# Moving both branch projections of a hybrid decoder step into the seven-product stage

## The chip, the cores and the metric

The kernel runs on one core of a Trainium2 chip. The metric is device time in microseconds (us) of one execution. TensorE is called PE below (its weight loads PEld), VectorE DVE, ScalarE ACT, GpSimd POOL; SyncE (SP) issues every DMA.

## The reference

One layer works on 2048 prompt tokens and 8 sample tokens, with 1024 channels, in float32:

```
proj = rmsnorm(x) @ w_in                       # q k v i f | o z_m | b c x z_c | g_m g_c
h    = mLSTM(q, k, v, i, f)                    # 4 heads, chunks over the tokens, carried state
h    = headnorm(h) * head_norm_w * sigmoid(o) * silu(z_m)
y_m  = h @ w_proj_m
y_c  = (silu(z_c) * b * conv3(c * x)) @ w_proj_c
mix  = sigmoid(g_m) * y_m + sigmoid(g_c) * y_c
y    = rmsnorm(x + mix @ w_out) * final_norm_w # and the new states C, n, m, conv
```

The two branch projections and the output projection are each 2056 x 1024 x 1024.

## The kernel before, in words

Every product of float32 matrices is made of three passes over numbers split in two: ACT copies a block to a rounded "high" part, DVE subtracts it from the block for the "low" part, and PE adds high x high, high x low and low x high in PSUM. The kernel has four stages, each a block of five engine programs that are tied by semaphores.

**Stage A** (`phase_a`) makes v and the gate inputs for 17 tiles of 128 tokens (the last has 8). A tile is 72 matmuls of 128x344. Tiles 0 and 1 are done together, weight block by weight block, as the blocks arrive; the other tiles follow one by one. PSUM has two sets of three banks, so tile i needs the evacuation (`evac`, by ACT and DVE) of tile i-2. A small matmul (`broadcast`) spreads each token's norm factor, from which DVE makes the normed, transposed x (`norm`, L463) that goes to memory for stage B. At the stage's end DVE and POOL make the first operands of stage B.

**Stage B** (`phase_b`) computes the other input columns by a seven-product scheme (2x2 blocks: contraction halves, two blocks of 128 outputs, two quarters of the tokens). A *pass* takes two quarters of 344 (or 340) tokens; there are three. In a pass the seven sums of x blocks are split once into `OH`/`OL`, and then come 36 *pairs* of output blocks. A pair is seven products of 12 matmuls (84 where the plain way needs 96). For each pair the seven operands of the weights are loaded (in pass 0 from `w_in`, with four sums by DVE and a store to `w_ops_d`; later sums come back from there), and split by ACT (`w_high`) and DVE (`w_low`) one pair ahead, in one set of seven places. After products 1, 2, 3, 5 and 6 DVE adds the product to a partial sum (L1305 to L1316); ACT copies products 0 and 4. The products use four PSUM banks in the order

```python
    BANK = (0, 1, 2, 3, 0, 2, 3)
```

so product 5 needs the addition of product 2, and product 2 of the next pair that of product 5. In the last pair of a pass (the *turn*) the next pass's x operands are split: `x_high` (ACT, L1144) after each product, then `x_low` (DVE, L1295); POOL makes two of the x sums in that pair (L1080, L1086) as soon as a place is free. The first pair of passes 1 and 2 is the last of the pass before again (`resident`), so its weights are neither loaded nor split. In `finish`, a pair's rows get their tanh, products and convolution while the next pair is multiplied. The mLSTM chunks and the sample decode run inside passes 1 and 2.

**Stage C** (`phase_c`) makes both branch projections the plain way: 7 tiles of 294 tokens, 16 output blocks, 8 contraction blocks, three matmuls each of 128x294 (L1968). Its weights are loaded and split at its start, `w_proj_m` being scaled by `head_norm_w`; DVE multiplies each result by 1 + tanh of the gate and adds the branches. During its last tile `w_out` is loaded and split.

**Stage D** (`phase_d`) multiplies by `w_out`, in 17 tiles of 128 tokens with 48 matmuls of 128x512, adds x and normalises.

All DMAs go out from SP in the order written; a DMA that waits for a semaphore holds up those behind it.

Of the kernel before, what the change touches and what calls it, by code (L numbers as in the profile page):

```python
# [28 lines left out]
P = 128  # L29
D = 1024  # L30
# [15 lines left out]
PASSES = [(0, 344), (680, 344), (1368, 340)]  # L46
# [3 lines left out]
TN = 294  # L50
NTC = 7
TP = TN * NTC
# [36 lines left out]
def build(nc, inputs, outputs):  # L89
# [4 lines left out]
    with top:  # L94
# [9 lines left out]
        g.w_ops_d = dram("w_ops_d", NPP, P, 4 * 4 * P)  # L104
        g.qT_d = dram("qT_d", NH, P, TP)
        g.kT_d = dram("kT_d", NH, P, TP)
        g.gate_d = dram("gate_d", KB, P, TP)
        g.hg_d = dram("hg_d", KB, P, TP)
        g.cv_d = dram("cv_d", KB, P, TP)
        g.tm_d = dram("tm_d", KB, P, TP)  # L110
        g.tc_d = dram("tc_d", KB, P, TP)
        g.mix_d = dram("mix_d", KB, P, TP)
# [7 lines left out]
        g.stage_in = {name: [top.enter_context(nc.semaphore(f"{name}_in{j}")) for j in range(2)] for name in ("wc", "mix")}  # L120
        g.mix_out = top.enter_context(nc.semaphore("mix_out"))
# [15 lines left out]
        g.RH = sbuf(nc, top, "RH", [P, KB, T], F32R)  # L137
        g.RL = sbuf(nc, top, "RL", [P, KB, T], F32R)
        g.RHf = g.RH[:, :, :].bitcast(F32)
        phase_c(nc, g)  # L140
# [12 lines left out]
def load_blocks(eng, g, par, c0, c1, signal):  # L153

    w = g.w_in[0].rearrange("(k p) n -> p k n", p=P)
    for j, k0, c in ((0, 0, c0), (4, 4, c0), (2, 0, c1), (5, 4, c1)):
        eng.dma_start(operand(g, par, j), w[:, k0:k0 + 4, bass.ds(c, P)]).then_inc(signal, 16)


def phase_a(nc, g):  # L160
# [45 lines left out]
    def third(i):  # L206

        return isinstance(i, int) and i == 2

    def raw_x(i, par):  # L210
        return g.XS[:, 3:4].rearrange("p s k n -> p (s k n)")[:, 0:D].rearrange("p (k n) -> p k n", k=KB) if third(i) else XT[par]

    def x_parts(i, par):

        if third(i):
# [17 lines left out]
    def over_tiles(eng, body, prepare=lambda: None):  # L233

        body(2, 0)
        with eng.Fori(0, 6) as j:
            body(2 * j + 3, 1)
            body(2 * j + 4, 0)
        body(NT - 2, 1)
# [3 lines left out]
    with nc.Block() as block:  # L243

        @block.sync
        def _(sp):
# [11 lines left out]
            def load_xT(i, par):  # L258
                n = rows(i)
                if not isinstance(i, int) or i > 2:  # L260
                    sp.wait_ge(raw_set, i - 1)
# [24 lines left out]
            load_w(NSTG + 3)  # L286
            load_x(2, 0)
# [3 lines left out]
            for i in range(2, NT):  # L291
# [4 lines left out]
                if rows(i) == P:  # L296
# [10 lines left out]
                if i == 2:  # L307
                    load_blocks(sp, g, 0, COL["q"], COL["k"], w0_in)
                    store(0, 0)
                if i == NT - 1:  # L310
                    sp.wait_ge(squared, NT)
                    load_blocks(sp, g, 1, COL["q"] + P, COL["k"] + P, w0_in)
# [1884 lines left out]
```

## Time and profile before

| | us |
|---|---|
| median of 3 runs | 2371.11 (2369.84 to 2372.47) |
| profiled execution | 2374.47 |
| its span, first to last instruction | 2372.7 |
| stage B's matmuls in that span | 221.94 to 1789.14 |
| stage C's matmuls | 1800.12 to 2168.75 |
| stage D's matmuls | 2173.12 to 2365.75 |

Times in the views count from the first instruction of the span. A matmul's record lasts longer than the distance to the next one, since matmuls overlap; stage times are read from starts.

### The profile page before, as it was taken

What the parts mean: (1) busy time and instruction counts of PE and PEld (TensorE: products, weight loads), DVE (VectorE), ACT (ScalarE), POOL (GpSimd) and SP (SyncE); (2) the same over time, 40 slices, a digit from 0 to 9 for tenths busy, and PEclk for the clock granted to TensorE, in tenths of its full rate; (3) what the DMA queues carried; (4) which work ended last, traced back from release to release, by engine and by line L of the source; (5) the groups of instructions that cost most, each with busy time, mean ns of one, the idle gap of its engine ahead of it and who ended that gap; (6) DMA issues with size and microseconds to landing.
All of it is one profiled execution on the core that took longest, in us unless ns stands there. A gap on an engine that the chain in (4) does not pass through costs nothing. (4 is left out here: it accounts for less than half of the span.)

```text
span 2372.7 us, 40951 instructions
## 1 busy us (share of the span) xinstructions
PE 2319.3 (98%) x14595; PEld 2251.5 (95%) x14595; DVE 1491.8 (63%) x2701; ACT 947.4 (40%) x1717; POOL 86.7 (4%) x86
## 2 busy tenths in 40 slices
PE   7998999999999999999999999999997999999998
PEld 7997999999999999999999999999997999998886
DVE  4436788988875677777676677777754433324333
ACT  4223444444454444555564444555553101002121
POOL 0012000000110000000020000000000000000000
PEclk9999999999999999999999999999999999999999
DMA  6664655455775665656765666566657533443442
GB/s 229 201 217 104 220 183 181 161 173 177 235 221 175 221 201 182 190 177 190 231 199 177 215 201 213 171 188 197 203 158 252 159 102 115 138 145 109 142 135 87
DMA packets 424977, 425.66 MB, mean 179 GB/s; under 512 B 32810, under 2 KB 363690, under 8 KB 424870
## 3 DMA queue, kind: packets, MB, share of 16 engines
q1 hardware_dynamic: 424870, 424.25, 56.6%
q8 instruction: 66, 1.08, 0.2%
q14 instruction: 41, 0.34, 0.0%
HBM read 297.36 MB, written 126.85 MB: 179 GB/s over the span
## 5 line engine op out<-in xcount | busy, mean ns | idle before, releaser
L1637 PE MATMUL b_g<-x_hi,w_hi 128*128 128x344 f32 (+1 forms) x3024 | 984.5, 326 | 12.4 <-DVE rows L1312 5.1
L1637 PE MATMUL b_g<-x_lo,w_hi 128*128 128x344 f32 (+1 forms) x3024 | 966.4, 320 | 0.0
L1637 PE MATMUL b_g<-x_hi,w_lo 128*128 128x344 f32 (+1 forms) x3024 | 965.3, 319 | 0.0
L1637 PEld LDWEIGHTS b_g<-x_hi,w_hi 128*128 128x128 f32 x3024 | 568.3, 188 | 20.5 <-DVE rows L1312 6.5
L1637 PEld LDWEIGHTS b_g<-x_lo,w_hi 128*128 128x128 f32 x3024 | 568.2, 188 | 1.7
L1637 PEld LDWEIGHTS b_g<-x_hi,w_lo 128*128 128x128 f32 x3024 | 568.2, 188 | 0.0
L1134 ACT ACTIVATE w_hi<-w_operands 128x512 fp32r<-128x512 f32 x519 | 323.3, 628 | 269.9 <-PE b_g L1637 259.6
L1274 DVE TENSOR_TENSOR w_lo<-w_operands,w_hi 128x512 fp32r<-128x512 f32 x519 | 353.4, 693 | 1.2
L1968 PE MATMUL c_g<-act_hi,RH 128*128 128x294 f32 x896 | 268.3, 299 | 12.0 <-DVE act_lo L1918 10.8
L1968 PE MATMUL c_g<-act_hi,RL 128*128 128x294 f32 x896 | 268.2, 299 | 0.0
L1968 PE MATMUL c_g<-act_lo,RH 128*128 128x294 f32 x896 | 267.7, 299 | 0.0
L1134 ACT ACTIVATE w_hi<-stages 128x512 fp32r<-128x512 f32 x216 | 134.1, 628 | 137.5 <-PE b_g L1637 117.7
L1968 PEld LDWEIGHTS c_g<-act_hi,RH 128*128 128x128 f32 x896 | 169.7, 189 | 12.6 <-DVE RL L1897 12.5
L1968 PEld LDWEIGHTS c_g<-act_lo,RH 128*128 128x128 f32 x896 | 170.3, 190 | 0.0
L1968 PEld LDWEIGHTS c_g<-act_hi,RL 128*128 128x128 f32 x896 | 169.9, 190 | 0.0
L1274 DVE TENSOR_TENSOR w_lo<-stages,w_hi 128x512 fp32r<-128x512 f32 x216 | 145.4, 683 | 10.9 <-ACT w_hi L1134 10.1
L563 PE MATMUL a_v<-wv_hi,xT_hi 128*128 128x344 f32 (+1 forms) x384 | 125.0, 325 | 12.4 <-DVE wv_lo L476 10.6
L1859 ACT ACTIVATE act_hi<-act_stage 128x2352 fp32r<-128x2352 f32 x13 | 28.2, 2171 | 257.5 <-PE c_g L1968 249.9
L1305 DVE TENSOR_TENSOR part<-part,b_g 128x344 f32<-128x344 f32 (+1 forms) x108 | 55.0, 509 | 114.1 <-PE b_g L1637 113.7
L563 PE MATMUL a_v<-wv_hi,xT_lo 128*128 128x344 f32 (+1 forms) x384 | 123.5, 322 | 0.0
L563 PE MATMUL a_v<-wv_lo,xT_hi 128*128 128x344 f32 (+1 forms) x384 | 123.4, 321 | 0.0
L2158 PE MATMUL d_g<-RH,mix_hi 128*128 128x512 f32 (+1 forms) x272 | 108.9, 401 | 4.2 <-DVE mix_lo L2100 4.2
(274 smaller groups left out, 2580.1 us busy)
## 6 DMA issues: line engine op xcount, KB each, us to landing
w_operands<-w_in SPq DMA_DIRECT2D x282, 256.0 KB, 5.2
stages<-w_ops_d SPq DMA_DIRECT2D x36, 768.0 KB, 5.6
w_operands<-w_ops_d SPq DMA_DIRECT2D x34, 768.0 KB, 4.8
stages<-w_in SPq DMA_DIRECT2D x72, 256.0 KB, 3.8
w_operands<-w_ops_d SPq DMA_DIRECT2D x70, 256.0 KB, 6.4
w_ops_d<-w_operands SPq DMA_DIRECT2D x18, 768.0 KB, 3.4
w_ops_d<-stages SPq DMA_DIRECT2D x18, 768.0 KB, 3.6
w_ops_d<-w_operands SPq DMA_DIRECT2D x36, 256.0 KB, 3.9
```

What stands on the lines that cost most here:

```text
L563: last = nc.tensor.matmul(V[3 * (i % 2) + j][:n, 0:VC], x[:, k, 0:n], w[:, k, j * VC:(j + 1) * VC], start=(k == 0 and m == 0), stop=(k == ...
L1134: nc.scalar.activation(LH[:, j], operand(g, par, j), ACT.Copy).then_inc(w_hi, 1)
L1274: nc.vector.tensor_tensor(LL[:, j], operand(g, par, j), LH[:, j].bitcast(F32), ALU.subtract).then_inc(w_ready, 1)
L1305: nc.vector.tensor_tensor(U2[:, 0:n], P1[:, 0:n], G[1][:, 0:n], ALU.add).then_inc(ev, 1)
L1637: last = nc.tensor.matmul(bank[:, 0:n], w[:, j, k, :], x[:, k, 0:n], start=(j < 4 and k == 0 and m == 0), stop=(k == 3 and m == 2), skip_g ...
L1859: nc.scalar.activation(AH[br][:, :, :], ST[br][:, :, :], ACT.Copy).then_inc(a_hi[br], 1)
L1968: last = nc.tensor.matmul(G[o % NB][:, 0:TN], w[:, k, c0:c0 + P], x[:, k, :], start=(k == 0 and m == 0), stop=(k == KB - 1 and m == 2))
L2158: last = nc.tensor.matmul(G[2 * par + j][:n, :], x[par][:, k, 0:n], w[:, k, j * N:(j + 1) * N], start=(step == 0), stop=(step == 3 * KB - 1))
```

## The change

Stage C is removed. Stage B gets six more passes of four pairs, three over `hg_d` with `w_proj_m` (passes 3 to 5) and three over `cv_d` with `w_proj_c` (6 to 8). Passes 3 and 6 make and store the weight sums as pass 0 does; passes 4 and 7 take the blocks in reverse, so that each later pass begins with a resident pair. The turns into passes 3 and 6 also split the first weights of the new matrix. `finish` multiplies the rows by the gates, and for the second branch adds the first one's rows, read back from `mix_d`. `head_norm_w` moves into the gate of stage B (one more ACT copy per pair of kind `oz`). Stage D loads and splits `w_out` itself, with its first two tiles done together, and its PE program is written out instead of looped. The zero padding of four buffers (four small DMAs) goes. In stage A, PE starts with 16 matmuls on a block of ones; tiles 0 and 1 report separately; their evacuations come before the first `norm`; tile 3 gets a place of its own; and the two x sums at the stage's end move from POOL to DVE.

```diff
-PASSES = [(0, 344), (680, 344), (1368, 340)]
+PASSES = [(0, 344), (680, 344), (1368, 340)] * 3
+NQP = 4
...
             for k in range(1, KB):
                 split(k)
+                if k == 3:
+                    square(0, 0)
                 if k == 4:
-                    square(0, 0)
-                if k == 5:
                     square(1, 1)
             hi(2, 0)
+            evac(0, 0)
+            evac(1, 1)
...
             lo(2, 0)
+            evac(0, 0)
+            evac(1, 1)
             norm(0, 0)
             norm(1, 1)
...
             pe.wait_ge(const_set, 4)
+            for _ in range(16):
+                nc.tensor.matmul(RB[0][:, 0:P], ones[:, :], ones[:, :], start=True, stop=True)
             pe.wait_ge(lo_set, 1)
...
-                    if j == (2 if i < 4 else 0) and i < NT - 1:
+                    if j == (2 if i < NT - 3 else 0) and 2 < i < NT - 1:
                         broadcast(i)
...
-            pool.wait_ge(w_lo, KB + 1)
-            nc.gpsimd.tensor_tensor(a, c, d, ALU.subtract).then_inc(s_set, 1)
...
+            dve.wait_ge(w_lo, KB + 4)
+            nc.vector.tensor_tensor(a, c, d, ALU.subtract).then_inc(s_set, 1)
...
-    BODIES = [dict(qk=2, oz=4, conv=8, gates=4)] + [dict(lead=1, qk=2, oz=4, conv=8, gates=3)] * 2
+    BODIES = [dict(qk=2, oz=4, conv=8, gates=4)] + [dict(lead=1, qk=2, oz=4, conv=8, gates=3)] * 2 + [dict(proj=2)] * 6
...
+    def turning(p, s, i):
+
+        return p < 8 and isinstance(i, int) and s in ("gates", "proj") and i == BODIES[p][s] - 1
...
+            def load_projection(pair, p, i, q):
+
+                branch, n = p // 6, blocks_of(p, i, q)
+                weights = (g.w_proj_m, g.w_proj_c)[branch]
...
+                if fresh(p):
+                    if i:
+                        sp.wait_ge(w_ops_out[q], stored + 32)
+                    load_blocks(sp, g, weights, q, c0, c1, w_raw_in[q])
+                elif resident(p, "proj", i, q):
+                    sp.sem_inc(w_ops_in[q], 80)
+                else:
...
+                    load_operands(weights, NPP + NQP * branch + n, q, c0, c1)
...
+            def load_factors(p, i, q):
...
+                for r in range(2):
+                    o = 2 * blocks_of(p, i, q) + r
+                    loads = [((g.tm_d, g.tc_d)[branch][o], TB[q][r])] + ([(g.mix_d[o], MR[q][r])] if branch else [])
+                    for rows, into in loads:
+                        sp.dma_start(into[:, 0:m], rows[:, c0:c0 + m]).then_inc(t_in[q], 16)
...
-                        nc.scalar.activation(ZT[:, 0:n], ER[:, q, 1, 0:n], ACT.Tanh, scale=0.5).then_inc(z_set, 1)
+                        nc.scalar.activation(ZT[:, 0:n], ER[:, q, 1, 0:n], ACT.Tanh, scale=0.5).then_inc(zt_set, 1)
+                        act.wait_ge(zt_set, 8 * p + 2 * i + q + 1)
+                        nc.scalar.activation(ZT[:, 0:n], ZT[:, 0:n], ACT.Copy, scale=g.hnw[:, sl(2 * i + q)]).then_inc(z_set, 1)
...
             act.sem_inc(h_set, 1)
-            for j in range(2, NOP):
+            for j in range(2, 4):
                 x_high(0, j)
...
-                elif not last_of_pass(p, s, i, q):
+                elif not last_of_pass(p, s, i, q) or p in (2, 5):
                     w_low(j - 1, pair + 1, 1 - q)
...
+                if s == "proj":
+                    if at == 0:
+                        dve.wait_ge(x_free, 2 * pair + 4)
+                        dve.wait_ge(ev, 5 * pair + 10)
+                        dve.wait_ge(t_in[q], tanhs_seen(p, i))
+                    if at < 2:
+                        row = (a, b)[at]
+                        nc.vector.scalar_tensor_tensor(out=row, in0=TB[q][at][:, 0:n], scalar=1.0, in1=row,
+                                                       op0=ALU.add, op1=ALU.mult).then_inc(prod_set, 1)
+                    elif at < 4 and p > 5:
+                        row = (a, b)[at - 2]
+                        dve.wait_ge(prod_set, prods_before(p, i, q) + 2)
+                        nc.vector.tensor_tensor(row, row, MR[q][at - 2][:, 0:n], ALU.add).then_inc(prod_set, 1)
...
-                        if p == 0 and extra != "turn" and j >= 5:
+                        if (fresh(p) and not turning(p, s, i) or p in (2, 5) and turning(p, s, i)) and j >= 5:
                             sums(pair + 2, half + 1, q, j - 5)
...
-def phase_c(nc, g):
...
+        def over_tiles(eng, weights, ahead, finish):
+
+            weights(0)
+            ahead(eng, 0, 0)
+            ahead(eng, 1, 1)
+            for k in range(1, KB):
+                weights(k)
+                if k == 5:
+                    ahead(eng, 2, 0)
...
+            for k in range(KB):
+                pe.wait_ge(w_lo, k + 1)
+                for i in range(2):
+                    pe.wait_ge(m_ready, i + 1)
+                    for j in range(2):
+                        last = product(i, j, k)
```

## Rows read from the trace of the kernel before

**Rows 1.** Page, part 1: busy time, share of the span, instructions.

```profile
PE 2319.3 (98%) x14595; PEld 2251.5 (95%) x14595; DVE 1491.8 (63%) x2701; ACT 947.4 (40%) x1717; POOL 86.7 (4%) x86
```

**Rows 2.** Windows by stage, all engines; the first row names the columns.

```profile
core 0: us, PE busy (x) PEld busy (x) DVE busy (x) ACT busy (x) POOL busy (x), PEclk, DMA share, GB/s
...
10.64:35.79 25.15, 25.15 (x147) 25.15 (x148) 11.24 (x11) 14.18 (x19) 2.04 (x2) 1.00 0.52 202
35.79:41.54 5.75, 0.28 (x3) 0.11 (x2) 5.58 (x22) 0.42 (x1) 0.00 (x0) 0.79 0.37 97
...
221.94:1789.14 1567.20, 1557.57 (x9833) 1538.49 (x9833) 1182.46 (x2162) 788.37 (x1521) 52.24 (x33) 1.00 0.62 193
1789.14:1800.12 10.98, 0.15 (x1) 0.03 (x1) 2.90 (x5) 4.06 (x5) 0.00 (x0) 0.70 0.38 114
1800.12:2168.75 368.63, 367.46 (x2688) 367.06 (x2688) 137.75 (x204) 53.37 (x37) 0.00 (x0) 0.99 0.44 144
2168.75:2173.12 4.37, 0.15 (x2) 0.00 (x1) 2.15 (x3) 2.00 (x2) 0.10 (x1) 0.93 0.52 185
2173.12:2365.75 192.63, 192.63 (x816) 150.43 (x816) 60.89 (x80) 31.85 (x47) 8.70 (x16) 0.98 0.42 131
```

**Rows 3.** Windows of four single pairs of stage B, line L1637 alone (PE, PEld).

```profile
281.49:294.76 13.27, 13.27 (x86) 13.27 (x85) 1.00 0.62 203
...
1256.02:1269.10 13.08, 13.08 (x86) 13.08 (x85) 1.00 0.61 194
708.02:722.47 14.45, 13.76 (x86) 13.20 (x85) 1.00 0.49 153
...
221.94:238.29 16.35, 14.05 (x84) 13.28 (x85) 1.00 0.68 114
```

**Rows 4.** Groups of instructions by line and shape: one of stage C's three.

```profile
L1968 PE MATMUL c_g<-act_hi,RH 128*128 128x294 f32 x896 | 268.3, 299 | 12.0 <-DVE act_lo L1918 10.8 <-DVE RL L1897 1.2
```

**Rows 5.** Timeline of DVE in an ordinary pair: start us, duration us, what.

```profile
299.79 0.86 DVE L1335 SCALAR_TENSOR_TENSOR rows<-z_tanh,rows 128x688 f32<-128x688 f32 x1
...
302.98 1.28 DVE L1274 TENSOR_TENSOR w_lo<-w_operands,w_hi 128x512 fp32r<-128x512 f32 x2
304.19 0.68 DVE L1289 TENSOR_TENSOR w_operands<-w_operands 128x512 f32<-128x512 f32 x1
```

**Rows 6.** Timeline of DVE at the turn from pass 0 to pass 1.

```profile
698.75 0.51 DVE L1305 TENSOR_TENSOR part<-part,b_g 128x344 f32<-128x344 f32 x1 [2.08 <-PE b_g L1637]
699.18 1.59 DVE L1295 TENSOR_TENSOR x_lo<-x_quarters,x_hi 128x1376 fp32r<-128x1376 f32 x1
700.68 0.51 DVE L1308 TENSOR_TENSOR part<-part,b_g 128x344 f32<-128x344 f32 x1
701.11 4.37 DVE L1295 TENSOR_TENSOR x_lo<-x_quarters,x_hi 128x1376 fp32r<-128x1376 f32 x1
...
716.95 0.50 DVE L1305 TENSOR_TENSOR part<-part,b_g 128x344 f32<-128x344 f32 x1
```

**Rows 7.** Timeline of POOL at the same turn.

```profile
700.85 3.17 POOL L1080 TENSOR_TENSOR x_quarters<-x_quarters 128x1376 f32<-128x1376 f32 x1 [67.97 <-DVE x_lo L1295]
```

**Rows 8.** Windows, all engines: a stretch with some of the densest DMA traffic.

```profile
1170.00:1180.00 10.00, 10.00 (x66) 9.85 (x65) 6.60 (x15) 7.83 (x20) 1.01 (x1) 1.00 1.07 373
```

**Rows 9.** Timeline of PE in stage A: two matmuls after a wait.

```profile
41.54 0.63 PE L563 MATMUL a_v<-wv_hi,w_hi 128*128 128x344 f32 x1 [5.47 <-DVE wv_stage L489]
...
207.69 0.33 PE L563 MATMUL a_v<-wv_hi,xT_hi 128*8 128x344 f32 x1 [1.80 <-DVE xT_lo L471]
```

**Rows 10.** Timeline of DVE in stage A.

```profile
35.96 4.22 DVE L463 SCALAR_TENSOR_TENSOR xT_normed<-xT_in,nw_col,a_rstd 128x128 f32<-128x128 f32 x16 [9.50 <-PE a_rstd L556]
```

**Rows 11.** Timeline of ACT at the start of stages B and D.

```profile
221.76 6.32 ACT L1144 ACTIVATE x_hi<-x_quarters 128x1376 fp32r<-128x1376 f32 x5 [1.96 <-PEq L243]
...
2170.75 2.00 ACT L2095 ACTIVATE mix_hi<-stages 128x1024 fp32r<-128x1024 f32 x2 [11.63 <-PEq L1790]
```

**Rows 12.** Timeline of DVE at the start of stage D.

```profile
2171.84 1.23 DVE L2100 TENSOR_TENSOR mix_lo<-stages,mix_hi 128x1024 fp32r<-128x1024 f32 x1 [1.94 <-ACT mix_hi L2095]
```

More of the change, by code:

```diff
@@ L419, in body @@
             def body(i, par):
-                if not third(i):
+                second = isinstance(i, int) and i == 2
+                if not second:
                     hi(i, par)
@@ L429, in body @@
                     diagonal(NT - 1, 0)
-                evac(i - 1, 1 - par)
+                if not second:
+                    evac(i - 1, 1 - par)
             def first_operands():
@@ L504, in body @@
             def body(i, par):
-                if not third(i):
+                second = isinstance(i, int) and i == 2
+                if not aside(i):
                     lo(i, par)
@@ L754, in rows_out @@
     def rows_out(eng, p, s, i, par):
+        if s == "proj":
+            if p == 3 and i == 0:
+                eng.wait_ge(row_out[2][par], 1 + 16 * rows_total(2, par))
+            n = sum(rows_total(o, par) for o in range(3, p))
+            eng.wait_ge(row_out[p][par], 1 + 16 * (n + DMAS[p] * 2 * i))
+            return
         if s == "lead":
@@ L789, in _ @@
         def _(sp):
-            for p in range(3):
+            for p in range(4):
                 for par in range(2):
@@ L1038, in _ @@
             before = None
-            for p in range(3):
+            for p in range(9):
                 for s, lo, hi, extra in SEGMENTS[p]:
@@ L1094, in body @@
                     chunk_rstd(chunk_of(p, s, i))
-                if extra == "turn":
+                if turning(p, s, i):
                     x_sums(p + 1)
@@ L1242, in body @@
                         step(p, s, i, q, j)
-                        if extra == "turn" and q == 1:
+                        if first_pair(p, s, i, q) and j + 4 < NOP:
+                            x_high(0, j + 4)
+                        if turning(p, s, i) and q == 1:
                             x_high(p + 1, j)
@@ L1248, in _ @@
             act.sem_inc(h_set, 1)
[L1249 removed]
+            for j in range(2, 4):
                 x_high(0, j)
[L1251 to L1253 removed]
+            over_segments(act, body)
         @block.vector
@@ L1593, in _ @@
             before = None
-            for p in range(3):
+            for p in range(9):
                 for s, lo, hi, extra in SEGMENTS[p]:
@@ L1605, in _ @@
                     before = (p, s, hi - 1)
+            for j in range(4):
+                finish(*before, 1, j)
         @block.tensor
```

693 lines of the change are left out of this document (285 added, 408 removed).

## The prediction, made before the changed kernel ran

> **What bounds the kernel now.** I read the page first: PE is busy for 98% of the span, DVE for 63%, ACT for 40% [rows 1]. So time goes only where PE gets less to do, or where it waits. The table of windows by stage says where its time lies [rows 2]: 1567 us in stage B, 369 in stage C, 193 in stage D, at a granted clock of 0.98 to 1.00. Between stages PE stands still: 5.75 us in stage A, 10.98 before C, 4.37 before D, and in the first two the granted clock falls to 0.79 and 0.70. Third come the windows of single pairs [rows 3]: an undisturbed pair of 84 matmuls takes 13.27 us with 344 columns and 13.08 with 340, so 0.158 and 0.156 us a matmul. Stage C has 3 x 896 = 2688 matmuls [rows 4] in 368.63 us, 0.137 each. Per column that is 0.459 ns against 0.466: the longer matmul gains little by its length, and what the change saves on PE is the seven products for eight.
>
> **Stage C becomes passes 3 to 8.** What goes is 10.98 + 368.63 = 379.6 us. What comes is 16 pairs of 344 columns and 8 of 340: 16 x 13.27 + 8 x 13.08 = 317.0 us. On PE alone the change is worth 62.6 us.
>
> *Turns.* Six new turns are the largest cost, and rows show one. At the turn from pass 0 to 1, DVE is at work without a break from 698.75 to 716.95 [rows 6]: seven `x_low` of 1.5 us (699.18 to 700.68), five additions of 0.43 (698.75 to 699.18), and twice 2.8 us more, where an `x_low` lasts 4.37 instead of 1.59 while POOL makes an x sum for 3.17 us [rows 7]. Together 10.5 + 2.15 + 5.6 = 18.2 us. Behind this comes the addition of product 2 of the next pair, and product 5 of that pair, which shares its bank, waits for it: from the start of that pair (708.02, [rows 3]) PE reaches product 5 at best after five of seven parts of 13.27 us, at 708.02 + 5 x 1.9 = 717.5; the addition, behind one more addition and a `w_low`, is over at 716.95 + 0.43 + 0.6 + 0.5 = 718.5. That is about the loss in that pair: 14.45 - 13.27 = 1.2 us [rows 3]. So DVE has no slack left at a turn, and I take it that each further us of DVE work ahead of that addition costs PE one us. The prices: 0.605 us for a `w_low` or a sum of weight blocks (302.98 to 304.19 for two), 0.87 for a row product of 688 columns [rows 5].
>
> - Into passes 4 and 5 (first branch): one row product in the turn and two in the next pair come ahead, 2.6 us; the one at the turn's product 0 fits into the 2.08 us in which DVE waits there [rows 6]. 1.2 + 2.6 = 3.8 each.
> - Into 7 and 8 (second branch, two more additions per pair): three and two, 4.4 us; 5.6 each.
> - Into 3: six `w_low` and three sums in the turn, one of each in the next pair, two copies of the final state (0.6 each): 13 x 0.6 = 7.8; 9.0.
> - Into 6: the same without the copies, but with three row products, 6.6 + 2.6 = 9.2; 10.4.
>
> In sum 38.2 us. The lower bound is six turns as before, 7.2 us; the upper I put at 55, if ACT, which splits fourteen operands instead of seven in the two turns with new weights, falls behind too.
>
> *Between turns.* An ordinary pair has on DVE seven `w_low` (4.2), five additions (2.2), two or four row products (1.7 or 3.5) and in passes 3 and 6 four sums (2.4): 8 to 12.3 us of 13.27, so it is hidden. POOL's two early x sums add 5.6 once per pass. ACT has no tanh here, and the extra copy in the pairs of kind `oz` lies under ACT's 40%; it makes DVE's row product 0.8 us later, with 1.9 us to the next product. Both I cost at nothing.
>
> *Transfers.* Pass 6 moves most: raw weights of two pairs 2.1 MB, stored sums 4.2, the next pass's operands 1.8, four factors of 0.35 per pair 5.6, rows 2.8, x quarters 2.8: 19.3 MB in 53.1 us, 364 GB/s, where stage B's mean is 193 at a share of 0.62 [rows 2]. The densest stretches of the trace reach 373 GB/s at a share of 1.07 [rows 8]; at that rate it takes 51.8 us, and the pass is stretched by its turn to 63. I put 3 us down for operands and factors that come late in pass 6, with bounds 0 and 20.
>
> The Trainium skill (DMA: Bandwidth & Descriptors, section Bandwidth) speaks against such passes: it asks for transfers of 1 MiB and more for three quarters of the peak, and gives 341 GB/s at 1 MB; these have 256 to 768 KB. By its 341 GB/s pass 6 would take 57 us, an estimate from that page, and the 3 us would be some 7. The trace shows 373 GB/s with transfers of this size queued behind each other, so it does not bear the rule out here.
>
> New stretch: 317.0 + 38.2 + 3 = 358.2 for 379.6, **21.4 us less**.
>
> **Stage A and the start of B.** (1) Tile 2 waits 5.75 us [rows 2], since DVE stood in `norm` for PE's broadcast and then ran 16 of them for 4.22 us before it evacuated tile 0 [rows 10]. With `evac` ahead of `norm`, and tile 0 reported nine matmuls before tile 1 ends (1.4 us, against about 1.2 for an evacuation), this wait goes: -5.75. (2) The first 144 matmuls take 25.15 us, at 0.158 they would take 22.75: 2.4 us of slow start, at a granted level that rises from 1.2 to 2.4 GHz. The matmuls on ones run before the first weights are there, so they cost nothing if they are done by 10.64; -2.4. (3) After the wait of 5.75 PE starts slowly again (0.63 us for a record, [rows 9]): -2. (4) Tile 16 waits 1.8 us for an `xT_lo` that DVE gets late behind POOL's x sum [rows 9]; both sums go to DVE, after it: -1.8. (5) A new wait: ACT's `hi(3)` is now behind `diagonal(2)`, which hangs on `norm(0)` and `norm(1)` in the middle of tile 2 (4.2 us from matmul 42 on), then POOL's factor, ACT's copy (1.0) and DVE's low part (1.2). That ends about 2.2 us after tile 2: +2.2. Sum -9.8; bounds -13 and +2, where the evacuation still comes late.
>
> Pair 0 of stage B takes 16.35 instead of 13.27 [rows 3]: ACT makes five `x_high` in a row for 6.32 us [rows 11] before it copies product 0. With three of them moved into the pair: -2.5 (bounds 0 and -4). Together **12.3 us less**.
>
> **Stage D.** Its 816 matmuls stay. Its start gets longer than 4.37 us: after the last product come an addition and four row products (0.5 + 3.5), the store's issue and the barrier (0.8), the first weight block's split by ACT and DVE (1.0 + 1.23) and the low part of tile 0 (1.23) [rows 11, 12]: 8.3, +3.9. Tile 1's block is only asked for then; two transfers of 0.5 MB and a split put it some 4 us behind tile 0's first six matmuls, which last 2 us: +2. **6 us more**, bounds 3 and 14.
>
> **Sum.** -21.4 - 12.3 + 6 = -27.7. The profiled execution took 2374.47, so 2346.8; it lies 3.4 us above the median of the runs shown, so against that median I say **2343 us**.
>
> **Rivals.**
> - *Turns stay cheap.* If DVE's added work falls where it now waits, six turns cost 7.2 instead of 38.2: 2343 - 31 = 2312. For it: DVE is busy in only 63% of the span. Against it: no gap on DVE through the whole turn [rows 6].
> - *The second branch is bound by transfers.* At the mean's ratio, 193/0.62 = 311 GB/s, pass 6 takes 62 us and pass 7, with 16.8 MB, 54. If this comes on top of the turns instead of beside them, some 9 + 1 us, and a few more for what queues up: 2355. For it: one queue, in order; against it: rows 8. It is also what the page's rule on small transfers would do.
> - *Stage A gives nothing.* PE's wait moves from tile 2 to tile 3 or 4, whose `norm` now comes late in a tile: 2343 + 10 = 2353.
> - *Slower than before: the factors are late in every pair.* DVE waits for `t_in` in its own order, and all additions stand behind it, so what it loses PE loses. SP issues the factors behind a pair's weights, about 5 us into the pair, and they are wanted one pair later; with 1.8 MB of weights (4.9 us at 373 GB/s) ahead of them, 1 to 3 us are left. It decides from 27.7 / 24 = 1.15 us a pair on; at 1 us in passes 3 to 5 and 2 in passes 6 to 8, 12 + 24 = 36 us, 2379.
>
> **How the numbers follow.** The forecast's case, 2333 to 2353, has 0.45; cheap turns 0.13; transfers 0.17; stage A without gain 0.13; slower 0.08; and 0.04 for several costs that cancel the gain just so. A measurement of this kernel can tell 0.2% (4.7 us). Only the last two cases are not faster: faster 0.88, same 0.04, slower 0.08. The range leaves out the far halves of the cheap turns and of the late factors: 2316 to 2364.
>
> **What would show it.** Pairs inside passes 3 to 8 at 13.27 and 13.08 us, and the pairs after a turn longer by 4 to 10, with the wait put down to DVE additions: else the price of a turn is wrong. DVE waits on DMA of factors inside `finish`: the slower rival. A DMA share near 1 in pass 6, with waits of ACT or DVE for weights: the transfers' rival. In stage A, no wait before tile 2 and one of about 2 us before tile 3. Some 8 us between the last product and stage D. I would be wrong above all if DVE's lag at a turn were not what sets PE's wait there.

## The result, and the profile after

The changed kernel takes 2379.56 us (median of 8 runs, 2374.95 to 2384.67), the kernel before 2371.99 in the same comparison: a ratio of 1.0035, 95% interval 1.0026 to 1.0044. It is slower by 0.35%, where 1.2% faster was forecast, and outside the range of 2316 to 2364. The profiled execution has a span of 2379.9 us, against 2372.7 before.

The page, part 1, of the changed kernel: busy time, share of the span, instructions. PE is busy for 25 us less than before [rows 1], DVE for 197 and ACT for 130 more.

```profile
PE 2294.2 (96%) x13955; PEld 2219.6 (93%) x13955; DVE 1688.6 (71%) x2908; ACT 1077.3 (45%) x1939; POOL 154.5 (6%) x107
```

The windows by stage, in the columns of [rows 2]: stage A with its gap to B, passes 0 to 2, passes 3 to 8, the gap before D, D.

```profile
10.72:217.90 207.18, 199.72 (x1258) 192.91 (x1259) 98.98 (x244) 62.66 (x100) 14.74 (x25) 0.99 0.60 193
217.90:1790.96 1573.06, 1560.89 (x9834) 1539.57 (x9835) 1197.53 (x2167) 818.11 (x1556) 64.52 (x37) 1.00 0.61 194
1790.96:2165.34 374.38, 334.21 (x2018) 327.59 (x2016) 311.42 (x398) 148.65 (x221) 64.84 (x21) 0.96 0.76 253
2165.34:2173.79 8.45, 0.00 (x1) 0.03 (x1) 6.16 (x7) 2.00 (x2) 0.10 (x1) 0.68 0.44 150
2173.79:2373.00 199.21, 192.61 (x816) 152.98 (x816) 69.13 (x87) 40.15 (x55) 8.83 (x16) 0.95 0.46 143
```

Set beside [rows 2], the four places of the forecast read as follows. Each number is a difference of spans, and the sum is that of the two whole spans.

| place | forecast | measured | off by |
|---|---|---|---|
| stage A, and pair 0 of B | -12.3 | -4.0 - 1.0 = -5.0 | +7.3 |
| the rest of passes 0 to 2 | 0 | 1573.06 - 1567.20 + 1.0 = +6.9 | +6.9 |
| passes 3 to 8 for stage C and the gap before it | -21.4 | 374.38 - 379.61 = -5.2 | +16.2 |
| from the last product to the end | +6 | 214.6 - 204.0 = +10.6 | +4.6 |
| sum | -27.7 | 2379.9 - 2372.7 = +7.2 | +34.9 |

So each place missed by some microseconds, all in the same direction, and the new passes by most. Pairs are counted through all passes, so passes 3 to 8 are the pairs 108 to 131, four to a pass. The windows of those behind the turns into passes 3 to 8 (108, 112, 116, 120, 124, 128) and of the third pairs of passes 3 and 6 (110, 122), in order of time:

```profile
1790.96:1812.03 21.07, 13.93 (x86) 13.15 (x85) 20.93 (x28) 8.80 (x13) 0.73 (x1) 1.00 0.39 127
1825.30:1846.25 20.95, 16.74 (x86) 16.22 (x85) 13.15 (x18) 5.00 (x9) 6.59 (x2) 0.84 0.89 285
1860.28:1876.30 16.02, 13.77 (x87) 13.20 (x86) 15.36 (x18) 6.86 (x10) 0.69 (x1) 1.00 0.61 206
1916.81:1934.20 17.39, 15.13 (x87) 14.58 (x86) 15.22 (x18) 6.82 (x10) 0.65 (x1) 0.90 0.61 198
1976.89:1999.07 22.18, 16.28 (x85) 15.50 (x85) 20.61 (x28) 6.82 (x11) 0.00 (x0) 0.84 0.49 163
2012.34:2032.84 20.50, 15.26 (x86) 14.75 (x86) 13.29 (x18) 5.00 (x9) 6.57 (x2) 0.92 0.80 262
2047.64:2064.44 16.80, 13.76 (x86) 13.20 (x85) 16.80 (x20) 6.89 (x10) 0.70 (x1) 1.00 0.90 308
2107.72:2125.90 18.18, 15.14 (x86) 14.59 (x85) 17.58 (x21) 6.82 (x10) 0.66 (x1) 0.91 0.69 237
```

Three things are to be read here. First, pairs after a turn lose 2.7 to 8.9 us against 13.27 and 13.08, with DVE busy nearly throughout, as forecast. Second, pairs 110 and 122 lose 7.7 and 7.2 us although DVE is busy for only 13.2 of 21 us; there the DMA share is 0.80 to 0.89. Third, in five of the eight rows the granted clock is below 1 (0.84 to 0.92) and PE is busy for 15.1 to 16.7 us with the work that takes 13.8 to 13.9 in the other three: its matmuls themselves are slower.

The timeline of PE in pair 110 shows the third point: behind a stop of 2.4 us the matmuls start 0.28 to 0.29 us apart and not 0.16. That is the lower of the two levels, 1.2 GHz.

```profile
1838.25 0.32 PE L1764 MATMUL b_g<-x_hi,w_lo 128*128 128x344 f32 x1
1840.94 0.62 PE L1764 MATMUL b_g<-x_hi,w_hi 128*128 128x344 f32 x1 [2.37 <-DVE part L1418]
1841.37 0.49 PE L1764 MATMUL b_g<-x_lo,w_hi 128*128 128x344 f32 x1
1841.65 0.49 PE L1764 MATMUL b_g<-x_hi,w_lo 128*128 128x344 f32 x1
```

I went through the starts of all 2016 matmuls of passes 3 to 8 in this timeline. What a step from one start to the next has over 0.158 us I counted as a wait where the step is over 0.45 us, and as slow where it lies between 0.2 and 0.45. The waits sum to 44.0 us and the slow steps to 13.0; with 317.0 of undisturbed pairs that makes 374.0. The waits lie for 25.9 us in the six pairs after a turn, for 12.0 in the third pairs 110, 122 and 126, and for 6.1 in the pairs before a turn. At the end of each of them PE waits for an addition of DVE. This is a count and not a price: slow matmuls ahead of a stop that DVE ends are covered by it, so a steady clock would not give back all of the 13.0 (run 2 has a case).

The second point is in the timelines of SP and DVE over the same stretch. SP stores the weight sums of pair 109 at 1814.14, issues the next pass's quarters at 1815.09 and the raw weights of pair 111 behind them, from 1821.73; DVE finds these weights at 1831.59, after 6.87 us:

```profile
1814.14 0.43 SPq L917 DMA_DIRECT2D w_ops_d<-stages  x1
1814.61 0.43 SPq L918 DMA_DIRECT2D w_ops_d<-w_operands  x1
1815.09 4.46 SPq L1029 DMA_DIRECT2D x_quarters<-hg_d  x4
1821.73 0.37 SPq L152 DMA_DIRECT2D stages<-w_proj_m  x1
...
1831.59 0.85 DVE L1391 TENSOR_TENSOR stages<-stages,w_operands 128x512 f32<-128x512 f32 x1 [6.87 <-DMA w_operands<-w_proj_m]
1832.79 3.19 DVE L1384 TENSOR_TENSOR w_lo<-w_operands,w_hi 128x512 fp32r<-128x512 f32 x1
```

Between 1819.55 and 1821.73 SP stands still. Its line 900 makes these loads wait until the store of the sums from the same places has landed, as the waits of SP say (us in all, times, longest us):

```profile
SPq L900 <- DMA w_ops_d<-w_operands: 2.4, 2, 2.1
```

In this stretch, and in the same one of pass 6, the DMA engines are full, by the windows:

```profile
1813.00:1832.00 19.00, 18.16 (x115) 17.88 (x114) 10.72 (x19) 6.00 (x11) 3.17 (x2) 1.00 1.07 382
2000.00:2020.00 20.00, 18.20 (x116) 17.91 (x114) 11.43 (x19) 6.03 (x11) 3.11 (x1) 1.00 1.07 375
```

Late weights are not all of it. Of PE's two stops in each of these pairs (2.00 and 2.53 us in 110, 3.01 and 2.55 in 122) the first ends right behind the late weights. Ahead of the second DVE works without a break, and there a `w_low` takes 3.2 us for 0.68, beside POOL's second early sum. The rows of pass 6:

```profile
2020.01 3.46 POOL L1181 TENSOR_TENSOR x_quarters<-x_quarters 128x1376 f32<-128x1376 f32 x1
2020.83 3.20 DVE L1384 TENSOR_TENSOR w_lo<-w_operands,w_hi 128x512 fp32r<-128x512 f32 x1
```

### The profile page after: what moved, and what is told of

It reads as the page before. It is cut to its first block and busy times, and to the rows that moved or that the text cites. A ratio compares the mean times of both kernels' runs of the same rounds, so it can differ in the third digit from the quotient of the medians.

```text
span 2379.9 us, 40468 instructions
## 1 busy us (share of the span) xinstructions
PE 2294.2 (96%) x13955; PEld 2219.6 (93%) x13955; DVE 1688.6 (71%) x2908; ACT 1077.3 (45%) x1939; POOL 154.5 (6%) x107
## 5 line engine op out<-in xcount | busy, mean ns | idle before, releaser
L1764 PE MATMUL b_g<-x_hi,w_hi 128*128 128x344 f32 (+1 forms) x3696 | 1207.6, 327 | 54.2 <-DVE part L1418 26.4
L1764 PE MATMUL b_g<-x_lo,w_hi 128*128 128x344 f32 (+1 forms) x3696 | 1186.4, 321 | 0.0
L1764 PE MATMUL b_g<-x_hi,w_lo 128*128 128x344 f32 (+1 forms) x3696 | 1185.4, 321 | 0.0
L1764 PEld LDWEIGHTS b_g<-x_hi,w_hi 128*128 128x128 f32 x3696 | 699.4, 189 | 70.8 <-issue 46.2
L1764 PEld LDWEIGHTS b_g<-x_lo,w_hi 128*128 128x128 f32 x3696 | 699.3, 189 | 1.7
L1764 PEld LDWEIGHTS b_g<-x_hi,w_lo 128*128 128x128 f32 x3696 | 699.1, 189 | 0.0
L1424 DVE TENSOR_TENSOR rows<-part,b_g 128x344 f32<-128x344 f32 (+1 forms) x132 | 67.2, 509 | 98.4 <-PE b_g L1764 96.4
L2085 PE MATMUL d_g<-wo_hi,mix_hi 128*128 128x512 f32 (+1 forms) x272 | 109.1, 401 | 15.0 <-DVE mix_lo L2012 11.3
L1405 DVE TENSOR_TENSOR x_lo<-x_quarters,x_hi 128x1376 fp32r<-128x1376 f32 (+1 forms) x61 | 117.0, 1937 | 2.6 <-ACT x_hi L1250 2.6
L1426 DVE TENSOR_TENSOR rows<-part,b_g 128x344 f32<-128x344 f32 (+1 forms) x132 | 67.1, 508 | 66.4 <-PE b_g L1764 65.7
L2085 PE MATMUL d_g<-wo_lo,mix_hi 128*128 128x512 f32 (+1 forms) x272 | 108.5, 399 | 0.0
```

The lines of the kernel that those rows point to most:

```text
L1405: nc.vector.tensor_tensor(OL[j][:, :, 0:n], x_source(p, j), OH[j][:, :, 0:n].bitcast(F32), ALU.subtract).then_inc(r_ready, 1)
L1424: nc.vector.tensor_tensor(ER[:, q, 1, 0:n], U2[:, 0:n], G[2][:, 0:n], ALU.add).then_inc(ev, 1)
L1426: nc.vector.tensor_tensor(ER[:, q, 0, n:2 * n], U2[:, 0:n], G[3][:, 0:n], ALU.add).then_inc(ev, 1)
L1764: last = nc.tensor.matmul(bank[:, 0:n], w[:, j, k, :], x[:, k, 0:n], start=(j < 4 and k == 0 and m == 0), stop=(k == 3 and m == 2), skip_g ...
L2085: last = nc.tensor.matmul(G[2 * par + j][:n, :], x[:, k, 0:n], w[:, k, j * N:(j + 1) * N], start=(k == 0 and m == 0), stop=(k == KB - 1 an ...
```

## The experiments

Times are medians; ratios are to the kernel before, with 95% intervals. Edits are made to the changed kernel (2379.56, 1.0035), those of runs 7, 8, 10 and 11 to the version of run 4. Line numbers in rows are those of the run's own kernel. Starts of PE differ by up to 2.2 us between executions (its first matmul on weights at 9.1 to 11.3), so places are compared by their own durations, each from one profiled execution.

**1. The order in the queue.**

```diff
-                if s in ("gates", "proj") and i == 0 and p < 8:
+                if s == "gates" and i == 0:
                     load_quarters(p + 1)
...
                     load_w(pair + 3, *following, 1)
+                    if s == "proj" and i == 0 and p < 8:
+                        load_quarters(p + 1)
```

> Against the changed kernel (2379.6 us) only one order is different: in passes 3 to 8 the four loads of the next pass's x quarters are issued behind the fourth pair's weights, not in front of them. Theory (order in the one queue): the third pairs of passes 3, 6 and 7 lost 7.7, 7.2 and 2.0 us to weights that came late behind 2.8 MB of quarters (some 7.5 us at 373 GB/s). These pairs fall to 13.3 to 14.5 us, the turns stay as they are: 14 us less, 2366. Rival (the bytes count, not their order): what the third pairs win the next turns lose, because the x sums now wait for the quarters: 2377 to 2382. Rival (DVE's own work makes these pairs long): third pairs unchanged, 2380.

Measured: 2375.88, ratio 1.0015 (1.0005 to 1.0025), 3.7 us less. The third pairs got shorter as the theory said (110 to 14.98, 122 to 17.40, 126 to 13.27: 11 us), but passes 3 to 8 together only from 374.4 to 373.4. The windows of pairs 110, 111, 122 and 123:

```profile
1826.18:1841.16 14.98, 13.51 (x86) 13.26 (x85) 9.78 (x14) 5.01 (x9) 5.89 (x2) 1.00 1.04 367
1841.16:1856.69 15.53, 13.51 (x86) 13.25 (x85) 15.53 (x16) 7.75 (x8) 6.03 (x3) 1.00 0.79 263
2011.83:2029.23 17.40, 14.39 (x87) 14.13 (x85) 11.43 (x15) 5.12 (x9) 6.22 (x2) 0.94 1.04 358
2029.23:2047.22 17.99, 15.44 (x85) 15.18 (x85) 17.99 (x18) 8.26 (x9) 6.28 (x2) 0.88 0.80 255
```

Pairs 111 and 123, which had 14.03 and 14.80, are now 15.53 and 17.99, with DVE busy all the time: the first rival comes nearest, most of the wait moves. The quarters come later, POOL's two early sums fall nearer to the turn (the first starts 9.0 us into pair 110, where it was 3.5), and the rows of pair 108 leave later too (DVE waits 4.26 us for that store in pair 110). Waits in passes 3 to 8 fell from 44.0 to 41.2 us and slow steps rose from 13.0 to 14.6.

**2. Less DVE time at the turn.** The two late x sums leave POOL's turn and go into DVE's `x_low(p, j)`:

```diff
...
-                    x_difference(p + 1)
-                    x_late(p + 1)
...
+                if p and j < 2:
+                    a, b, c, d = (quarter(g, p, slot) for slot in range(4))
+                    dve.wait_ge(r_ready, 7 * p + j + 1)
+                    dve.wait_ge(t_set, 4 * p + j + 2)
+                    if j == 0:
+                        nc.vector.tensor_tensor(a, c, d, ALU.subtract).then_inc(t_set, 1)
+                    else:
+                        nc.vector.tensor_tensor(d, quarter(g, p, 4), d, ALU.subtract).then_inc(t_set, 1)
```

> Against the changed kernel: at every turn the two late x sums are made by DVE, not by POOL. Theory (DVE's lag sets PE's wait at a turn): each of the two costs DVE 2.8 us while POOL works for 3.17, and 1.6 when DVE makes it itself, so DVE is ahead by some 2.4 us and the pairs after the six new turns get shorter by that (21.1 to 18.7, 16.0 to 13.6, 22.2 to 19.8 and so on), the two old turns by their 1.1: some 15 us less, 2364. Rival (ACT's copies or weights that come late hold PE there): under 1 us a turn, 2375 to 2380. Rival (more work for the busiest engine at that place): the pairs get longer, 2385.

Measured: 2360.10, ratio 0.9956 (0.9939 to 0.9973), 19.5 us less. By the profiles passes 3 to 8 give 15.0 us of this, as expected; more of it lies in places that the edit does not touch (stage D 206.1 to 202.4 us, pair 0 15.35 to 14.06), where slow matmuls come and go. The rows of the changed kernel show the price again, as in [rows 6, 7]: a `w_low` of 0.68 us takes 3.46 while POOL makes its sum.

```profile
1783.23 3.17 POOL L1187 TENSOR_TENSOR x_quarters<-x_quarters 128x1376 f32<-128x1376 f32 x1 [20.83 <-DVE x_lo L1405]
...
1783.49 3.46 DVE L1384 TENSOR_TENSOR w_lo<-w_operands,w_hi 128x512 fp32r<-128x512 f32 x1
```

With the sums on DVE, pairs 112, 116 and 128, and a sum on DVE:

```profile
1855.01:1868.27 13.26, 13.26 (x86) 13.24 (x85) 12.61 (x17) 5.84 (x9) 0.00 (x0) 1.00 0.69 236
1909.27:1922.39 13.12, 13.12 (x87) 13.07 (x86) 12.50 (x17) 5.82 (x9) 0.00 (x0) 1.00 0.65 204
2093.33:2107.23 13.90, 13.32 (x86) 13.07 (x85) 13.90 (x19) 5.82 (x9) 0.00 (x0) 1.00 0.81 273
...
1847.33 1.59 DVE L1397 TENSOR_TENSOR x_quarters<-x_quarters 128x1376 f32<-128x1376 f32 x1
```

A sum on DVE costs 1.5 us to the next instruction's start, so DVE saves 2 x (2.78 - 1.5) = 2.6 us a turn, and PE's waits in these three pairs fall by 2.57 (all that there was), 2.57 (all) and 2.62, in pair 124 by 2.66: at a turn a us of DVE is a us of PE. The pairs win up to 4.3 us, because the slow steps behind the waits go with them (1.6 us each in 116 and 128). In pair 108 the wait fell by 2.8 us, but this time the level fell behind it (0.84, 2.95 us of slow steps), and it takes 21.05 as before. In pair 120 it fell by 1.1 only, and in 119 before it rose by 0.9. Counted from the start of 119, DVE's addition and the product of PE that waits for it both come 1.7 us earlier; but the slow steps of 119 fell from 1.4 to 0.2 us, so PE is there sooner and waits instead. That is the case of slow matmuls that a stop covers.

The Trainium skill (SBUF — State Buffer, section Who interferes with whom) says that a DVE instruction with two inputs in SBUF and a GpSimd instruction that reads SBUF exclude each other. By that rule 3.17 us of POOL are up to 3.17 lost on DVE, an estimate from that page; the trace agrees, with 2.78.

**3. Four small waits.** In the pairs of kind `oz` ACT scales the other tanh row, and DVE takes its two products accordingly (not shown here); tile 2 of stage D gets PSUM banks of its own; the first weights of stage B are loaded two tiles later; and there are more matmuls on ones.

```diff
...
-                        nc.scalar.activation(ZT[:, 0:n], ER[:, q, 1, 0:n], ACT.Tanh, scale=0.5).then_inc(zt_set, 1)
+                        nc.scalar.activation(ZT[:, 0:n], ER[:, q, 1, 0:n], ACT.Tanh, scale=0.5).then_inc(z_set, 1)
                         act.wait_ge(zt_set, 8 * p + 2 * i + q + 1)
-                        nc.scalar.activation(ZT[:, 0:n], ZT[:, 0:n], ACT.Copy, scale=g.hnw[:, sl(2 * i + q)]).then_inc(z_set, 1)
+                        nc.scalar.activation(ER[:, q, 0, 0:n], ER[:, q, 0, 0:n], ACT.Copy, scale=g.hnw[:, sl(2 * i + q)]).then_inc(a_scaled, 1)
...
-    G = [psum(nc, ctx, f"d_g{j}", [P, N]) for j in range(4)]
+    G = [psum(nc, ctx, f"d_g{j}", [P, N]) for j in range(6)]
...
-                if i == 2:
+                if i == 4:
                     load_blocks(sp, g, g.w_in, 0, COL["q"], COL["k"], w0_in)
...
-            for _ in range(16):
+            for _ in range(28):
```

> Against the changed kernel, four edits at four places that do not touch each other. (a) In the pairs of kind oz ACT scales the other tanh row, behind the one DVE waits for: if the extra copy on that path made pairs 45 to 49 and 81 to 85 longer, 3.9 us come back there; if DVE's work did, nothing. (b) Tile 2 of stage D gets PSUM banks of its own: if the 4.15 us wait at its start is for tile 0's bank, it goes to under 0.5; if for its operand, it stays. (c) The first weights of stage B are loaded two tiles later in stage A: if tile 3's 2.75 us wait is for x rows that come late behind them, it goes; if for DVE, it stays. (d) 28 matmuls on ones instead of 16, so that PE has no pause of 2.3 us before its first weights: if the granted level fell in that pause, the first 144 matmuls take 22.8 instead of 24.4; if it is low there anyway, no change. All four: 2379.6 - 3.9 - 3.9 - 2.7 - 1.6 = 2367.5; none: 2379.6.

Measured: 2364.39, ratio 0.9973 (0.9964 to 0.9983), 15.2 us less, and each of the four is found at its place. The waits in the changed kernel, by the timelines of DVE (oz, pair 46), PE (stage D, tile 2), ACT (stage A, the square of tile 4, in front of tile 3's diagonal) and PE (that tile's broadcast):

```profile
848.30 0.93 DVE L1458 SCALAR_TENSOR_TENSOR rows<-z_tanh,head_norm_q,rows 128x688 f32<-128x688 f32 x1 [1.76 <-ACT z_tanh L1288]
...
2206.79 0.76 PE L2085 MATMUL d_g<-wo_hi,mix_hi 128*128 128x512 f32 x1 [3.76 <-DVE y L2068]
...
58.61 1.06 ACT L366 ACTIVATE w_operands<-xt 128x1024 f32<-128x1024 f32 x1 [10.07 <-DMA xt<-x_prompt]
...
60.10 0.49 PE L561 MATMUL a_rstd<-rstd_diag,a_ones 128*128 128x128 f32 x2 [2.43 <-ACT rstd_diag L381]
```

With the edits the ten pairs 45 to 49 and 81 to 85 take 5.0 us less, tile 2 of D (which has the two added banks) starts without a wait, tile 3 of A takes 11.66 instead of 14.49, and the first 144 matmuls take 22.84 instead of 24.35, by the window of the edited kernel below. Stage D as a whole is 9.2 us shorter by the profiles, more than its wait: slow steps there fell by 4.4 us too.

```profile
9.93:32.77 22.84, 22.84 (x146) 22.62 (x145) 12.43 (x14) 11.85 (x13) 1.10 (x2) 1.00 0.62 251
```

**4. All of these together.** The edits of 1, 2 and 3.

> The edits of the three runs before this one together. If their waits stand behind one another in time, the gains add up: 2379.6 - 14 - 15 - 12 = 2339, 1.4% under the kernel before. If late weights and DVE's lag cover each other at the turns, less: 2350 or so.

Measured: 2341.75, ratio 0.9877 (0.9861 to 0.9894): the best version, 1.2% under the kernel before. The gains of the medians add up (3.7 + 19.5 + 15.2 = 38.3, measured 37.8). By place they do not: passes 3 to 8 are 19.6 us shorter, where the three runs alone gave 1.0, 15.0 and -1.8, which may mean that the later quarters are worth more once DVE makes the late sums. Pairs 111, 119, 123 and 127 are long now (16.5, 19.0, 20.0, 18.5 us). The window of passes 3 to 8:

```profile
1779.88:2134.62 354.74, 330.55 (x2018) 325.53 (x2016) 305.59 (x407) 148.57 (x220) 34.57 (x10) 0.97 0.79 266
```

**5 and 9. Matmuls on constants in PE's waits**, 18 of them in the first run, 9 in the second.

```diff
+                if s == "proj" and q == 0 and (j == 4 and (i == 0 or fresh(p)) or j == 2 and i == 1 and fresh(p)):
+                    for _ in range(18):
+                        nc.tensor.matmul(PN[:, 0:P], ones[:, :], cumU[:, :], start=True, stop=True)
```

> Against the changed kernel: PE runs 18 matmuls on constants (128 by 128 by 128, into a bank that nobody reads any more) ahead of product 4 of the first pair of each of passes 3 to 8, and ahead of products 2 and 4 of the third pair of passes 3 and 6, where the trace shows it waiting for 2.2 to 4.7 us. Theory (after a stop the granted level falls, and the matmuls behind it run at 0.29 instead of 0.158 us): of the 13.0 us that passes 3 to 8 lose in slow matmuls about 10 come back, 2370, the waits stay as long as they were. Rival (the level falls for another reason): the slow matmuls stay, 2380, or a few us more where a wait is shorter than the fillers.

> As the run with 18 matmuls on constants, with 9: the trace of that run shows that each of them is two passes of 0.112 us, so 18 took 4.0 us and were longer than most of the waits that they were to fill; 9 take 2.0. Theory (PE's stops bring the level down): slow matmuls fall from 13.0 to about 5 us as they did with 18, and this time the pairs do not get longer by the fillers: 2379.6 - 8 = 2372. Rival (level has another cause): 2380.

Measured: 2383.03 (1.0054, 1.0037 to 1.0071) with 18 and 2375.75 (1.0024, 1.0015 to 1.0034) with 9. Slow steps fell from 13.0 to 4.8 us with 18, which were too long, and to 8.8 with 9. Pair 116, whose wait 9 of them fill, is a clean case, by its window with 9:

```profile
1917.96:1933.80 15.84, 15.60 (x105) 15.04 (x103) 15.22 (x18) 6.82 (x10) 0.66 (x1) 1.00 0.55 169
```

17.39 at 0.90 became 15.84 at 1.00, with DVE's work the same: the stop had cost 1.6 us beside itself; pair 128 went from 18.18 to 16.64. One execution proves little here, since the level behind one stop differs from run to run. Over all the profiles it holds: in pairs 112, 116, 124 and 128 of the changed kernel and of runs 1, 3 and 6, whose PE program is the same there, 10 of 16 have 1.6 to 1.7 us of slow steps, and with 18 or 9 fillers 0 of 8 (0.15 to 0.44 us). In 108, 110, 120 and 122, where other waits stayed, the level still fell, and only 3.8 of the 8 us that I expected came back.

**6. Fewer bytes.** The kernel leaves out the loads of the row factors and the wait for them, and the row products read what the buffers held.

```diff
-                    load_factors(p, i, 0)
+                    pass
...
-                if s == "proj":
-                    load_factors(p, i, 1)
...
-                        dve.wait_ge(t_in[q], tanhs_seen(p, i))
```

> Against the changed kernel: the loads of the row factors (gate rows and first branch's rows) are left out, the row products read what the buffers held, so DVE's work is the same and 2.8 MB a pass less (5.6 in passes 6 to 8) go through the queue. Theory (bytes ahead of the fourth pair's weights make the third pairs long): 1.4 MB less ahead of them in pass 3 and 2.8 in pass 6 are 3.8 and 7.5 us at 373 GB/s; pair 110 falls from 20.95 to 16 or less, pair 122 from 20.5 to 13.3, pair 126 from 15.3 to 13.3; the turns stay: 12 us less and some slow matmuls with them, 2366. Rival (DVE's work, not bytes): third pairs within 1 us of before, 2378 to 2380.

Measured: 2365.55, ratio 0.9973 (0.9963 to 0.9983). Pairs 110 and 122:

```profile
1825.33:1840.73 15.40, 13.49 (x86) 13.23 (x85) 13.22 (x18) 4.89 (x9) 5.96 (x2) 1.00 0.44 166
2006.92:2021.76 14.84, 13.50 (x87) 13.24 (x86) 14.84 (x19) 4.89 (x9) 4.37 (x2) 1.00 0.28 107
```

They fell by 5.5 and 5.7 us with the same instructions on DVE, pair 126 to 13.27, and passes 3 to 8 to 362.8: it is what goes through the queue ahead of the weights that makes these pairs long. What is left of their waits (2.07 and 1.50 us) stands behind POOL's early sums, in 110 behind a wait of DVE for weights too (2.63 us). The run takes away issues of SP along with bytes, and the traces part the two. In the changed kernel SP issues factors and rows from 1808.25 to 1814.09, and only then the store that the weights of pair 111 wait for; that store lands at 1821.67, 3.63 us ahead of pair 110. Without the factors the store is issued at 1809.38 and lands at 1815.92, 9.41 us ahead of that pair. Of these 5.8 us 4.8 are SP's earlier issue and 1.0 the quicker landing. Run 1 shows the bytes: with the quarters behind them the weights land 2.8 to 6.7 us after their issue, with the quarters in front 7.5 to 9.8.

**7 and 8. All x sums on DVE**, beside the edits of run 4, with the quarters late and early.

```diff
...
-                    x_sums(p + 1)
...
+                        if turning(p, s, i) and q == 1 and j == 0:
+                            a, b, c, d = (quarter(g, p + 1, slot) for slot in range(4))
+                            dve.wait_ge(xs_in, quarters_seen(p + 1))
+                            nc.vector.tensor_tensor(b, c, b, ALU.subtract).then_inc(t_set, 1)
+                            dve.wait_ge(t_set, 4 * p + 5)
+                            nc.vector.tensor_tensor(d, b, a, ALU.add).then_inc(t_set, 1)
```

> The version with all edits together, and the two early x sums of each turn on DVE as well, at product 0 of the last pair, so that POOL makes none. Theory: the pairs before the turns (16.5, 19.0, 20.0, 18.5 us in that version) are long because POOL's early sums, now late behind the quarters, take 2.8 us each from DVE; on DVE they cost 1.6: 2.4 us less and the slow matmuls behind such waits, eight times, some 12: 2330. Rival (these pairs wait for the quarters or for row stores in the queue, not for DVE): no change, 2340, or more since DVE itself now waits for the quarters.

> The run before this one with the quarters again in front of the fourth pair's weights. If the order of the queue is worth something once DVE has slack, the third pairs lose 5 to 8 us each again, and the turning pairs win some: 2335 to 2340, against 2330. If only the bytes count, the two versions are the same.

Measured: 2349.55 (0.9917, 0.9901 to 0.9934) and 2352.90 (0.9924, 0.9908 to 0.9941). The profiled execution of the first is the fastest of its four, 2342.74, so its pairs flatter it. Against run 4, pairs 123 and 127 win 1.7 and 1.6 us as the theory said, but 111 and 119 nothing, 107 and 115 lose 3.6 and 1.7, and 110 and 120 2.1 and 1.7. A likely reason for 107 and 115, not tested: the early sums had fallen into pairs in which DVE had slack, and at product 0 of the last pair it has none. And the two orders of the queue cannot be told apart.

**10. Fillers in the best version.** 9 ahead of product 4 of the first pair of passes 3 and 6, 6 ahead of product 4 of the last pair of passes 3 to 7.

```diff
+                if s == "proj" and j == 4 and (i == 0 and q == 0 and fresh(p) or i == 1 and q == 1 and p < 8):
+                    for _ in range(9 if q == 0 else 6):
+                        nc.tensor.matmul(PN[:, 0:P], ones[:, :], cumU[:, :], start=True, stop=True)
```

> The version with all edits together (2341.8), with 9 matmuls on constants ahead of product 4 of the first pair of passes 3 and 6 and 6 ahead of product 4 of the last pair of passes 3 to 7, where that version waits. Theory: of its 10.2 us of slow matmuls in passes 3 to 8 about 6 come back: 2336. Rival: none of them, 2342 to 2344.

Measured: 2343.75 (0.9882, 0.9865 to 0.9898), no change against run 4. Slow steps fell from 10.2 to 7.7, pairs 108 and 120 by 1.5 each, and pairs 110 and 122 got longer by 2.5 and 2.9. Why these two did is open; in run 11, which has no fillers, they take 16.15 and 18.11 us, much the same, so the fillers need not be the cause.

**11. Row products three products later**, on top of run 4.

```diff
+                if s == "proj" and at < 3:
+                    return
                 if s == "proj":
+                    at -= 3
                     if at == 0:
...
-            for j in range(4):
+            for j in range(NOP):
                 finish(*before, 1, j)
```

> The version with all edits together, with the row products of a pair in passes 3 to 8 done three products later in the next pair (at its products 3 to 6 in place of 0 to 3), behind the additions of products 1 to 3. Theory (at a turn a us of DVE work ahead of those additions is a us of PE's wait): the pairs in front of the turns and behind them get shorter by some 1 to 2 us each, 8 us in all: 2334. Rival (DVE's total work over the two pairs sets it, in whatever order): 2340 to 2342. Rival (products that come later hold back stores, factors and, behind them in the one queue, weights): over 2344.

Measured: 2352.04 (0.9915, 0.9898 to 0.9931), 10 us more: the second rival. Passes 3 to 8 take 364.0 instead of 354.7 us; most of it is in pass 7, where pair 124 has 17.56 instead of 13.46. There ACT waits for weights, by its timeline:

```profile
2037.04 2.19 ACT L1230 ACTIVATE w_hi<-stages 128x512 fp32r<-128x512 f32 x4 [7.87 <-DMA w_operands<-w_ops_d]
```

## Why the prediction was wrong, step by step

*Product for product.* Right: the undisturbed pairs of passes 3 to 8 take 13.27 and 13.09, and PE's work there fell as forecast.

*Turns.* The mechanism was right, and the price too high: 25.9 us of waits in the six first pairs where 38.2 were forecast (7.6 and 6.4 into passes 3 and 6 for 9.0 and 10.4; 2.6 to 3.4 for 3.8 and 5.6). Some 6 more lie in the pairs ahead of the turns. Run 2 showed one us for one us, but my floor of 1.2 us a turn was no floor: 5.6 us of a turn are POOL's, of which 2.6 can be had back, and four of the six pairs then wait 0 to 0.74 us.

*Transfers.* The term that was mis-sized: 3 us forecast, 12.0 us of waits measured in the third pairs, within the bounds of 0 and 20 but four times the value. I had summed a pass and set it against the pass's length. What decides is shorter, a chain in front of the weights of the fourth pair: SP issues the factors, then the store of the sums, whose landing the weights wait for, and the next pass's quarters stand in front of them in a queue that is full at a share of 1.07. Run 6 shortened the issues, run 1 the queue, and in run 1 most of the wait moved elsewhere. I had looked for it in pass 6; it is in pass 3 as well. Some of the 12.0 is not the transfers' alone: POOL's early sums, which I had put at nothing, stretch DVE by 2.5 us just where the late weights have used up its slack.

*The granted clock.* The step that was missing. Every wait was priced at its own length. The sum of the waits in passes 3 to 8 was forecast at 38.2 + 3 = 41.2 us and is 44.0, near it because turns that were too dear cover transfers that were too cheap, which is luck; but behind the waits 13.0 us more go in matmuls at the lower level, and that is most of the 16.2 us missed there. Pair 0 of stage B and stage D have it too, below. I had the sign of it in [rows 2], 0.70 and 0.79 in the gaps, and used it for stage A alone. Runs 5 and 9 showed it.

*Between turns.* "At nothing" was wrong for the extra copy in the pairs of kind oz. I had named its cover, 1.9 us to the next product; but in passes 1 and 2 these pairs also carry the decode work, and DVE has no slack there; those of pass 0, without that work, take what they took. The ten pairs 45 to 49 and 81 to 85 take 4.8 us more than before, and run 3 gave that back (5.0) by scaling the row that is not waited for first. The other 2.1 us of this place lie in a few single pairs and were not followed.

*Stage A.* Four of five terms came as forecast: the wait of 5.75 at tile 2 is gone, tile 2 itself starts without the slow matmuls (11.85 us up to the next wait for 13.64), the wait at tile 16 is gone, and tile 3 waits anew (0.89 and 1.99 us for 2.2). Of the slow start 0.8 came back for 2.4, as the matmuls on ones end 2.3 us before the first weights; with 28 of them it was 1.5 more. And a new wait of 2.75 in tile 3 was not in the sum: its diagonal stands in ACT's order behind the square of tile 4, whose rows were queued behind the first weights of stage B; run 3 took it away. Pair 0 won 1.0 for 2.5: its waits fell by 2.4 us, from 2.8 to 0.4, but 1.4 more went in slow steps; in runs 2 and 6, which have next to none there, the pair takes 14.06 and 14.09 and the 2.5 is nearly all there.

*Stage D.* The gap is 8.45 us for 8.3. Tile 1's operand cost some 3 for 2. Some 4 us at tile 2 I had not seen: with tiles 0 and 1 fused both banks come free at the same time. Run 3 took it away with two more banks. Two more terms nearly cancel: slow steps behind these stops, some 7 us for 3 before, and a gain, since the PE program written out takes 10.88 us for an ordinary tile where the loop took 11.16, some 4.5 us in the stage.

*Which rival.* None of them as I had put them. The one on the slower side names 2379 us, the time measured, but by chance: it had the factors late, and in passes 3 to 8 DVE never waits for one. What came is a mixture: transfers bound in part, stage A without half of its gain, and the clock on top.

## What to carry to other kernels

A wait of the matmul engine is to be priced by its length and by the matmuls behind it: where the profile's granted clock falls in gaps, the matmuls behind a stop can cost nearly as much again (here 1.4 to 3.1 us in a pair, behind stops of 2 to 4.5), and not every time. Queue arithmetic belongs to the few microseconds between a transfer's issue and its use, not to a whole pass, and what the issue itself waits for, such as a store that has to land, belongs to it; here leaving transfers out gave 14.0 us and another order 3.7. And an operation "hidden by slack" has to be checked in the pair with the least slack, not in the ordinary one.

## What the runs showed of the hardware

Whether the level falls behind a stop varies between executions of the same PE program. Pair 112 has a wait of 2.57 us in the changed kernel and in run 1, and 2.58 in run 3, which changes nothing in passes 3 to 8. It takes 16.02 us at a granted clock of 1.00 in the first, and 17.56 and 17.58 in the others, with 1.7 us of slow steps. The executions of the changed kernel spread over 9.7 us with the mean clock from 0.986 to 0.990, those of the kernel before over 4.3. The Trainium skill (TensorE: Matmul & The Clock Gate, section What's actually happening) has the slower level as the state that PE returns to when idle, and says of a kernel's start that the number of slow matmuls varies from run to run; these rows agree, and show it behind stops within a kernel. What decides in a given stop is left open.
